# Sample attention of one decode step: scores and value products in four column tiles of 32 rows, softmax on 128 rows

## What was changed

The query operand has 32 columns to a pair of groups. Each score product is written to 32 rows of a bank, at row 32 * (2h + gp), where h is the half of the keys and gp the pair of groups; so scores, masks, maxima and exponentials are on 128 rows and half the columns. Two small products bring the maximum of the other half and add the sums of both halves. Keys and probabilities are turned in a ring of three banks; four of ten key banks are copied out by VectorE, and the values stand ahead of the keys in a loop pass. The masks made in the selection stage get 128 rows.

```diff
-                            f, lo = slice(HD * g2, HD * g2 + HD), 32 * gp + 16 * g2
+                            f, lo = slice(HD * g2, HD * g2 + HD), 16 * g2
...
-                        last = nc.tensor.matmul(bank[b // 4][0:ROWS, P * (b % 4):P * (b % 4) + NCMP], Q.q2[:, 2 * b + gp, :],
-                                                K.kc[:, b, gp, 0:NCMP], start=(gp == 0), stop=(gp == 1))
+                        last = nc.tensor.matmul(bank[b // 4][32 * gp:32 * gp + 32, P * (b % 4):P * (b % 4) + NCMP],
+                                                Q.q2[:, 2 * b + gp, :], K.kc[:, b, gp, 0:NCMP], start=True, stop=True)
...
+                nc.vector.tensor_copy(Q.mask_slc[:, :, :], bank[7][:, 0:256].rearrange("p (b c) -> p b c", b=NB))
+KEY_GROUPS, P_GROUPS = SUB * 2 // 4 + 2, 3
+ON_VECTOR = (3, 5, 7, 9)
+def turn_groups():
+    table, done = {}, [0, 0]
+    def add(*name, vector):
+        done[vector] += 1
+        table[name] = (len(table) % 3, vector, done[vector])
+    def keys(b):
+        for k in range(KEY_GROUPS):
+            add("key", b, k, vector=int(k in ON_VECTOR))
+    keys(0)
+    for b in range(NB):
+        if b + 1 < NB:
+            keys(b + 1)
+        for n in range(P_GROUPS):
+            add("p", b, n, vector=0)
+    return table
...
-        p = s.sb("p", [ROWS, PAST + 512 + 64])
-        pt = s.sb("p_t", [P, 3, 8, ROWS])
-        st, tmp = s.sb("stats", [ROWS, 8]), s.sb("gated", [P, 2, 2, 16])
-        inv, o_rows = s.sb("inverse_sums", [ROWS, 2]), s.sb("o_rows", [ROWS, 2, 2 * P])
-        bank = [s.bank(f"b{i}") for i in range(8)]
+        o_win, o_new, width = HALF_KEYS, HALF_KEYS + 256, HALF_KEYS + 256 + NS
+        p, pt = s.sb("p", [P, width]), s.sb("p_t", [P, 11, P])
+        st, inv, tmp = s.sb("stats", [P, 12]), s.sb("inverse_sums", [P, 2]), s.sb("gated", [P, 2, 2, 16])
+        o_rows = s.sb("o_rows", [P, 2, P])
+        swap, both = s.sb("swap_halves", [P, P]), s.sb("both_halves", [P, P])
+        ring, S = [s.bank(f"turned{i}") for i in range(3)], [s.bank(f"scores{i}") for i in range(3)]
+        O, OT = s.bank("o"), s.bank("o_t")
...
+        def emptied(eng, *g):
+            eng.wait_ge(ev[table[g][1]], table[g][2])
+        def filled(eng, *g):
+            eng.wait_ge(turned, order.index(g) + 1)
+        def keys_copied(eng, b):
+            emptied(eng, "key", b, KEY_GROUPS - 1)
+            emptied(eng, "key", b, KEY_GROUPS - 2)
+        def copy_keys(eng, copy, b, k):
+            filled(eng, "key", b, k)
+            if b:
+                eng.wait_ge(sc, b)
+            dst, r = (KT, 2 * k) if k < 8 else (KW, 2 * (k - 8))
+            copy(dst[:, :, P * r:P * r + 2 * P].rearrange("p g (r n) -> p g r n", r=2),
+                 bank_of("key", b, k)[:, :].rearrange("p (r g n) -> p g r n", r=2, g=2)).then_inc(ev[table["key", b, k][1]], 1)
...
+                def reserve(*g):
+                    i = order.index(g)
+                    if i >= 3:
+                        emptied(pe, *order[i - 3])
...
                 def scores(b):
+                    keys_copied(pe, b)
                     if b:
                         pe.wait_ge(nm, b)
+                    for k in range(2):
+                        for h in range(2):
+                            for gp in range(2):
+                                lo = HALF_KEYS * h + 512 * k
+                                nc.tensor.matmul(S[k][32 * (2 * h + gp):32 * (2 * h + gp) + 32, :], Q.q2[:, 2 * b + gp, :],
+                                                 KT[:, gp, lo:lo + 512], start=True, stop=True)
+                    if b:
+                        pe.wait_ge(pn, b)
+                    for h in range(2):
+                        for gp in range(2):
+                            nc.tensor.matmul(S[2][32 * (2 * h + gp):32 * (2 * h + gp) + 32, 0:256], Q.q2[:, 2 * b + gp, :],
+                                             KW[:, gp, 256 * h:256 * h + 256], start=True, stop=True)
                     for br in range(2):
                         for gp in range(2):
+                            last = nc.tensor.matmul(S[2][32 * (2 * br + gp):32 * (2 * br + gp) + 32, 256:256 + NS],
+                                                    Q.q2[:, 2 * b + gp, :], K.kt[:, 2 * br + gp, NP:NT], start=True, stop=True)
                     last.then_inc(sc, 1)
...
+                    for n in range(P_GROUPS):
+                        reserve("p", b, n)
+                        for j in range(4 * n, min(4 * n + 4, 11)):
+                            m = P if j < 10 else NS
+                            last = nc.tensor.transpose(bank_of("p", b, n)[0:m, P * (j % 4):P * (j % 4) + P], p[:, P * j:P * j + m],
+                                                       G.ident[:, :])
+                        last.then_inc(turned, 1)
...
                 def values(b):
+                    emptied(pe, "p", b, P_GROUPS - 1)
                     pe.wait_ge(wv_in[b % 2], 16 * (b // 2 + 1))
+                    if b:
+                        pe.wait_ge(oread, b)
+                    def tile(br, h, gp, j, m, v, start, stop):
+                        rows = slice(32 * (2 * h + gp), 32 * (2 * h + gp) + 32)
+                        return nc.tensor.matmul(O[rows, P * br:P * br + P], pt[0:m, j, rows], v, start=start, stop=stop)
+                    for j in range(8):
+                        for h in range(2):
+                            for gp in range(2):
+                                lo = 512 * (8 * h + j) + 256 + P * gp
+                                tile(0, h, gp, j, P, Z[b % NZ][:, lo:lo + P], j == 0, h == 1 and j == 7)
+                    for gp in range(2):
+                        tile(0, 0, gp, 10, NS, K.vn[0:NS, 2, 0, P * gp:P * gp + P], False, True)
+                    for j in range(2):
+                        for h in range(2):
+                            for gp in range(2):
+                                tile(1, h, gp, 8 + j, P, WV[:, b % 2, 2 * h + j, P * gp:P * gp + P], j == 0, h == 0 and j == 1)
+                    for gp in range(2):
+                        last = tile(1, 1, gp, 10, NS, K.vn[0:NS, 2, 1, P * gp:P * gp + P], False, True)
+                    last.then_inc(pv, 1)
+                def other_max(b):
+                    pe.wait_ge(mx, b + 1)
+                    nc.tensor.matmul(S[2][:, 288:290], swap[:, :], st[:, 0:2], start=True, stop=True).then_inc(other, 1)
+                def total_sums(b):
+                    pe.wait_ge(sums, b + 1)
+                    nc.tensor.matmul(S[2][:, 290:292], both[:, :], st[:, 6:8], start=True, stop=True).then_inc(total, 1)
...
+                for k in range(KEY_GROUPS):
+                    turn_keys(0, k)
                 scores(0)
+                pe.wait_ge(setup, 1)
                 for b in range(NB):
                     if b:
                         values(b - 1)
+                    for k in range(KEY_GROUPS):
+                        if k == 2:
+                            other_max(b)
+                        if b + 1 < NB:
+                            turn_keys(b + 1, k)
                     turn_p(b)
+                    total_sums(b)
                     if b:
                         turn_out(b - 1)
                     if b + 1 < NB:
...
+                for k in range(KEY_GROUPS):
+                    if k not in ON_VECTOR:
+                        copy_keys(act, nc.scalar.copy, 0, k)
                 for b in range(NB):
+                    for k in range(KEY_GROUPS):
+                        if b + 1 < NB and k not in ON_VECTOR:
+                            copy_keys(act, nc.scalar.copy, b + 1, k)
+                        if k == 4:
+                            act.wait_ge(nm, b + 1)
+                            nc.scalar.activation(p[:, 0:o_win], p[:, 0:o_win], ACT.Exp, scale=SCALE, bias=st[:, 4:5],
+                                                 accum_out=st[:, 6:7])
+                            nc.scalar.activation(p[:, o_win:o_new], p[:, o_win:o_new], ACT.Exp, scale=SCALE, bias=st[:, 5:6],
+                                                 accum_out=st[:, 7:8])
+                            for br, rows in ((0, upper), (1, lower)):
+                                last = nc.scalar.activation(p[rows, o_new:], p[rows, o_new:], ACT.Exp, scale=SCALE,
+                                                            bias=st[rows, 4 + br:5 + br], accum_out=st[rows, 8:9])
+                            last.then_inc(ex, 1)
...
+                    for k in range(2):
+                        m = Q.mask_slc[:, b, :].unsqueeze(1).unsqueeze(3).to_broadcast([P, 4, 32, 4])
                         nc.vector.tensor_tensor(p[:, 512 * k:512 * k + 512].rearrange("p (s c n) -> p s c n", s=4, n=4),
+                                                S[k][:, :].rearrange("p (s c n) -> p s c n", s=4, n=4), m, ALU.add)
...
+                    for br, rows in ((0, upper), (1, lower)):
```

(164 more changed lines are left out.)

43 lines of the change are left out of this document (18 added, 25 removed).

## The computation

```python
def masked_softmax(s, mask):
    s = jnp.where(mask, s.astype(jnp.float32), -jnp.inf)
    m = jnp.max(s, -1, keepdims=True)
...
    e = jnp.exp(s - m)
    return e / jnp.maximum(jnp.sum(e, -1, keepdims=True), 1e-30)

def nsa_cmp_slc(q, q_pos, kc, vc, gather_slc, n_slc):
...
    s2 = jnp.einsum('qgid,qgnkd->qgink', qg, kv[..., 0, :]) * ATTN_SCALE
    p2 = masked_softmax(s2.reshape(Q, N_KV_HEADS, HEADS_PER_KV, n_sel * SLC_BLOCK), mask)
...
    o_slc = jnp.einsum('qgim,qgmd->qgid', p2.astype(v_sel.dtype), v_sel)
```

## Where the time went without the edit

| what | value |
|---|---|
| median of 3 runs | 2600.22 us (2599.62 to 2607.33) |
| the profiled execution's own time | 2608.56 us |
| its span in the trace | 2606.4 us |
| TensorE busy, whole span | 2256.9 us (87%) |
| VectorE busy, whole span | 1510.0 us (58%) |
| ScalarE busy, whole span | 1127.3 us (43%) |
| first key transpose to last output sum of the sample attention | 1424.2 to 1686.0 us |

### Its profile

The page is one execution under the profiler, slowest core; times in us unless marked ns, Lnnn a source line. Parts: engine busy times, 40 slices in busy tenths (PEclk is TensorE's granted clock), DMA queues, the critical chain, the costliest instruction groups (busy, mean ns, idle before and its releaser), DMA issues. The chain is left out here.

```text
span 2606.4 us, 29399 instructions
## 1 busy us (share of the span) xinstructions
PE 2256.9 (87%) x11350; PEld 1777.7 (68%) x11351; DVE 1510.0 (58%) x2083; ACT 1127.3 (43%) x1704; POOL 74.3 (3%) x110
## 2 busy tenths in 40 slices
PE   6974897847998869989888898766999999999998
PEld 4753787836998645557776454455888888888886
DVE  4034898843443037751365323215889889889885
ACT  3112232203332137751343333204777777777774
POOL 4000000000000000000100000000000000000000
PEclk8986898868999879988576999877999999999999
DMA  5101000024442473410301344166999999999992
GB/s 185 65 1 44 2 1 1 1 103 162 162 162 112 179 250 148 179 29 15 129 1 45 141 162 162 27 169 204 337 362 360 357 363 358 357 364 360 358 355 101
DMA packets 291217, 447.95 MB, mean 172 GB/s; under 512 B 41880, under 2 KB 254088, under 8 KB 288626
## 3 DMA queue, kind: packets, MB, share of 16 engines
q1 hardware_dynamic: 287324, 374.61, 42.7%
q0 software_dynamic: 3456, 71.30, 6.7%
q10 hardware_dynamic: 294, 0.11, 0.0%
HBM read 438.53 MB, written 14.85 MB: 174 GB/s over the span
## 5 line engine op out<-in xcount | busy, mean ns | idle before, releaser
L2744 DVE TENSOR_TENSOR moe.w_gate_up_lo<-mw.raw,moe.w_gate_up_hi 128x2048 fp32r<-128x2048 f32 x176 | 403.0, 2290 | 88.9 <-ACT moe.w_gate_up_hi L2687 88.1
L2687 ACT CAST moe.w_gate_up_hi<-mw.raw 128x2048 fp32r<-128x2048 f32 x176 | 337.8, 1920 | 116.9 <-PE moe.b L1121 112.5
L1119 PE MATMUL moe.b<-moe.w_gate_up_hi,moe.x_block_hi 128*128 128x512 f32 x704 | 284.9, 405 | 1.4 <-DVE moe.x_block_lo L2744 1.4
L1121 PE MATMUL moe.b<-moe.w_gate_up_hi,moe.x_block_lo 128*128 128x512 f32 x704 | 276.8, 393 | 0.0
L1120 PE MATMUL moe.b<-moe.w_gate_up_lo,moe.x_block_hi 128*128 128x512 f32 x704 | 276.4, 393 | 0.0
L2744 DVE TENSOR_TENSOR moe.w_down_lo<-mw.raw,moe.w_down_hi 128x2048 fp32r<-128x2048 f32 x88 | 201.4, 2289 | 14.1 <-ACT moe.w_down_hi L2693 13.8
L2693 ACT CAST moe.w_down_hi<-mw.raw 128x2048 fp32r<-128x2048 f32 x88 | 168.4, 1914 | 46.7 <-PE moe.b L1121 45.5
L1534 DVE COPY cmp.rows_t<-cmp.b 64x256 f32<-64x256 f32 (+1 forms) x288 | 114.0, 396 | 73.0 <-PE cmp.b L1501 69.5
L1119 PEld LDWEIGHTS moe.b<-moe.w_gate_up_hi,moe.x_block_hi 128*128 128x128 f32 x704 | 133.5, 190 | 29.6 <-DVE moe.x_block_lo L2744 1.8
L1121 PEld LDWEIGHTS moe.b<-moe.w_gate_up_hi,moe.x_block_lo 128*128 128x128 f32 x704 | 133.4, 189 | 28.5
L1120 PEld LDWEIGHTS moe.b<-moe.w_gate_up_lo,moe.x_block_hi 128*128 128x128 f32 x704 | 133.6, 190 | 27.9
(11 more groups left out here) (571 smaller groups left out, 4266.5 us busy)
## 6 DMA issues: line engine op xcount, KB each, us to landing
mw.raw<-in_moe_w_gate SPq DMA_DIRECT2D x176, 512.0 KB, 6.1
mw.raw<-in_moe_w_up SPq DMA_DIRECT2D x176, 512.0 KB, 7.8
mw.raw<-in_moe_w_down SPq DMA_DIRECT2D x176, 512.0 KB, 6.8
rin.w_rkv<-in_rw_w_rkv SPq DMA_DIRECT2D x3, 4096.0 KB, 18.3
ffn.w<-in_ffn_w_gate SPq DMA_DIRECT2D x11, 1024.0 KB, 5.2
ffn.w<-in_ffn_w_up SPq DMA_DIRECT2D x11, 1024.0 KB, 7.5
ffn.w<-in_ffn_w_down SPq DMA_DIRECT2D x10, 1024.0 KB, 6.2
out_win_kv_sample<-in_state_win_kv SPq DMA_DIRECT2D x1, 8128.0 KB
```

The lines of the kernel that those rows point to most:

```text
L1119: nc.tensor.matmul(out, w_hi, x_hi, start=start, stop=False)
L1121: return nc.tensor.matmul(out, w_lo, x_hi, start=False, stop=stop)
L2687: nc.scalar.copy(wgu_hi[:, h % 3], raw_gu(t, x)).then_inc(gu_high, 1)
L2744: return nc.vector.tensor_tensor(out, x, high, ALU.subtract)
```

## Measured

The edit saved 4.9% of the run time.

| | before | after |
|---|---|---|
| median | 2599.92 us (4 runs) | 2474.09 us (4 runs, 2467.69 to 2475.52) |
| ratio of after to before | | 0.9509, 95% interval 0.9481 to 0.9536 |
| sample attention, first transpose to last gated sum | 261.8 us (1424.2 to 1686.0) | 134.2 us (1414.8 to 1549.0) |
| mean turn, first scores to last scores in seven turns | 30.9 us | 15.2 us |

The kernel became 126 us faster, and the sample attention alone 127.6 us shorter. (The spans of the two profiled executions, 2606.4 and 2465.9 us, differ by more; the prompt attention, which the change leaves alone, ran at another granted clock in them, 0.64 before and 0.78 after.) A turn is one pass of TensorE's loop, the work of one sequence. Seven turns of 15.7 us less are 110 us; the rest, 17.7 us, lies in the stage's two ends.

What follows compares the result with a forecast made beforehand. The prediction took TensorE as the bound: values 6.5, keys 6, probabilities and sums 2.8 and scores 6 make 21.3 us a sequence against 30, some 8.7 less, about seven and a half times: 65 us, so 2537 us, range 2505 to 2590.

Steps and rivals of the forecast that it cites:

- TensorE sets the time in this stage: Sample attention: in the 30 us of one sequence TensorE is busy 27.94 us, VectorE 5.51 and ScalarE 9.58.
- Overlap of about two: Score and value products: two tiles' products run at once, not four, since two halves on one tile must follow each other.
- scores 6 us and values 6.5: Products of one sequence: scores fall from 11.0 us to some 6, values from 10.0 to 6.5.
- The forecast's own figure for an overlap of four: Score and value products: if four tiles' products run at once, the kernel takes about 2510 us.
- half a turn's gain for the two ends: Whole stage: the gain of some 8.7 us a sequence counts about seven and a half times, 65 us.
- Keys about 6 us: Key transposes: stay about 6 us; two engines copy, but exponentials stand among ScalarE's copies and the maxima exchange adds a round trip.
- Probabilities and sums 2.8 us: Transposes of probabilities and outputs, with sums: stay at 2.3 us plus 0.5 of new waits.
- The load's wait falls away: Load of the next rows: its wait, 10.7 us in six sequences, 1.8 each, goes, as freed buffers have a whole turn.
- Masks and maxima stay hidden behind the values: VectorE's masks and maxima: on half the columns they shrink and add no time beside the value products.
- The way to a slower kernel: Tiles don't overlap, and doubled value instructions and the exchange cost 5 us a sequence: about 2635 us; chance of slower 0.08.
- Without any overlap: Score and value products: they keep 21 us, only the load's wait goes, and the kernel takes about 2590 us.

## Review

### Why the prediction was wrong

The main cause of the 126 us: TensorE runs products for different column tiles of 32 rows at the same time, four at a time in the order of the change. With the same products ordered so that neighbours lie on one tile, the kernel took 2555.4 us, 81 us of the 126 gone, and tiles still overlap a little in that order.

- TensorE sets the time in this stage, and only its work counts: right for the kernel before. It was busy 27.94 of 30 us there, and a turn (the work of one sequence) shrank by what scores and values lost. In the short turn the other engines and the load count too, as said below.
- Overlap of about two, because the two halves of an f32 product must follow each other on their tile: this step failed. The halves do follow each other (with neighbours on one tile, four records took 1.74 us, 0.43 each), but four neighbours run their first halves together and then their second halves. 16 score records of 512 columns started in 1.74 us with four tiles in turn, 8 with two, 4 with one. The Trainium skill, TensorEngine Tiling (Array Packing), section Overview, gives a speedup of up to 4 where a small dimension of the product is at most 32. The trace agrees for the 32 output rows of a tile here, 16 records against 4 in the same time. The forecast gave scores 6 us and values 6.5; they took 2.2 and 3.3.
- The terms were also too large for an overlap of two, and this is most of the miss of 63 us. With two tiles in turn scores took 3.5 us, values 4.9 and the whole kernel 2487.9 us, not 2537; the step from two to four is worth the other 15 us or so. The forecast's own figure for an overlap of four, 2510, was 36 us too high as well. The forecast halved the 11.0 us of the scores of one turn, but that turn held a stretch at a lower granted clock (0.57 over 1551.20 to 1555.20 us, so mostly at 1.2 and not 2.4 GHz, right behind the transposes of probabilities); the scores of the last sequence, without it, took 9.1 us. Half of that is 4.5; the 3.5 were reached because the next pair's records start beside the last ones of the pair before. And it took a turn before as 30 us, with keys from the middle of their stretch on: from the first key transpose of that turn to the next it was 32.3 us. It took half a turn's gain for the two ends, which gave 17.7 us. The lines of the kernel before (timeline of TensorE; the second line, with the clock behind POOL, is busy time by engine): the first key transposes of that turn and of the next, the low clock, the start and the end of the last scores.

```profile
1530.74 6.12 PE L2004 MATMUL smp.b<-g.ident,nsa.rows_ab 128*128 128x128 f32 x32 [2.51 <-DMA nsa.rows_ab<-in_cache_slc_kv,nsa.cache_rows]
...
1551.20:1555.20 4.00, 4.00 (x9) 1.13 (x8) 2.07 (x12) 0.58 (x3) 0.00 (x0) 0.57 1.21 481
...
1563.00 1.09 PE L2004 MATMUL smp.b<-g.ident,smp.rows_c 128*128 128x128 f32 x8 [0.79 <-DMA smp.rows_c<-in_cache_slc_kv,nsa.cache_rows]
...
1648.74 3.65 PE L2015 MATMUL smp.b<-smp.keys_t,nsa.q 128*64 128x512 f32 x8
...
1657.81 7.10 PE L2059 MATMUL smp.b<-nsa.rows_ab,smp.p_t 128*64 128x256 f32 x32
```

- Keys about 6 us, with the exponentials among ScalarE's copies as a cost: near, 6.8 us with a wait of 1.80 us for ScalarE (8.2 before in the turn that the forecast read as 6.3). The Trainium skill, TensorEngine Tiling (Array Packing), section Performance Considerations, warns that tiling speeds up TensorE but not the copies out of its banks. The trace agrees, since the keys and their copies, 6.8 of 14.45 us, are now the longest piece of the turn.
- Probabilities and sums 2.8 us with 0.5 of new waits: 2.0, no such wait. The two small products for maxima and sums cost 0.14 us each in TensorE's order.
- The load's wait falls away, since a freed buffer has a whole turn until it is read: right, from 10.7 to 1.8 us in six sequences, but only just. A load takes 14.9 us from its issue to its landing (median of four), and a turn at the full clock that waits for no rows 14.4; TensorE waits 0.15, 0.73 and 0.93 us for rows in three of the turns. With the values put back behind the keys the kernel took 2530.6 us and waited 11 us a turn for rows.
- Masks and maxima stay hidden behind the values: right in that TensorE doesn't wait for them in the whole turns, but it is values and the first key transposes together that hide them, and little is to spare. With masks, maxima and exponentials done twice the kernel took 47 us more, and TensorE waited 2.89 us for the maxima in the turn read.
- The way to a slower kernel, no overlap and a dearer order of products: it didn't occur. Without any overlap the forecast had about 2590 us; with neighbours on one tile, the nearest run to that, the kernel took 2555.4, 47 us less than before. Of this rest the traces show parts: 4.7 us a turn less in the scores up to the next keys (11.7 to 7.0, with the wait for rows, the low clock and the overlap at a tile's end in it), 1.2 in the values, about 1.1 in the keys (8.2 to 7.1); how much each single edit gave was not tried, and stays open. The kernel before with the values ahead as its only change took 2625.5 us, so that edit by itself did not give it.

### What to carry to other kernels

Where a product's output has few rows, write products that don't depend on each other to different column tiles and issue them in turn, tile by tile round: the order decides, since the same products grouped by tile gave most of the gain back. Then look at what the shorter turn uncovers, here the load (54 us), the softmax (47 us) and the copies, because what hid behind a long product no longer does. (In brackets: what the kernel lost when the old order of values and keys came back, and when the softmax was done twice.) When a factor is taken on a measured stretch, first take out the waits and the low clock that stand in it, and see that a window has not cut the stretch.

### What the runs showed of the hardware

Four products for four tiles start almost together: the windows view of the changed kernel, score products of cached keys alone, counts four products and four weight loads in the first 50 ns.

```profile
1481.95:1482.00 0.05, 0.02 (x4) 0.03 (x4) 0.50 0.00 0
```

TensorE also starts a product for a free tile a little ahead of one that stands earlier in the order and whose tile is busy: with the products grouped by tile, the next tile's first record of 512 columns started at 1503.93, together with the first half of the tile's window product and 0.21 us ahead of its second half, which stands earlier in the order. It did not start at 1502.19, while that tile's first four records were still to come.
